# A new order of the steps inside an attention visit, on TensorE and on VectorE

**Trace summary.** One profiled execution on the slowest core, in us unless ns is written; L12 is line 12 of the kernel. 1 busy time (PEld: TensorE's weight loads), 2 busy tenths in 40 slices (PEclk: granted clock), 3 DMA queues, 4 the chain that ended last, 5 costly groups with the idle time before them and its releaser, 6 DMA issues.

```text
span 973.5 us, 23670 instructions
## 1 busy us (share of the span) xinstructions
PE 953.5 (98%) x9958; PEld 902.2 (93%) x9958; DVE 620.1 (64%) x1223; ACT 398.8 (41%) x794; POOL 395.4 (41%) x295
## 2 busy tenths in 40 slices
PE   6999999999999999999999999999999999999996
PEld 6999999999999999899999999999998788788896
DVE  6467667667676766738932226467667867877635
ACT  7522324242424234325432233432227757865423
POOL 2265445454545444512244441442105534445343
PEclk9999999999999999999999999999999989999999
DMA  9521222313131313333233323321113223333104
GB/s 364 185 67 54 83 70 67 91 45 113 46 91 45 91 46 113 110 113 100 81 131 131 131 87 114 88 88 44 44 45 94 68 65 94 98 102 84 37 30 145
DMA packets 52921, 89.96 MB, mean 92 GB/s; under 512 B 15720, under 2 KB 34760, under 8 KB 52688
## 3 DMA queue, kind: packets, MB, share of 16 engines
q1 hardware_dynamic: 52528, 88.10, 28.2%
q10 hardware_dynamic: 288, 0.35, 0.1%
HBM read 70.80 MB, written 17.64 MB: 91 GB/s over the span
## 4 chain that ended last, share of the span: by engine, by line
PE 95%; DVE 2%; ACT 1%; issue 1%; DMA 0%; SPq 0%; DVEq 0%; ACTq 0%
PE G L1732 67%; PE G L2039 8%; PE R L1801 3%; PE R L1732 2%; PE R L1970 2%; PE R L1984 2%; PE R L1823 1%; PE R L1812 1%; PE R L1826 1%; PE R L2014 1%; PE R L2004 1%; PE R L1763 1%; PE R L1776 1%; DVE SP L1570 0%; PE R L1832 0%
## 5 line engine op out<-in xcount | busy, mean ns | idle before, releaser
L1732 PE MATMUL G<-XH,WH 128*128 128x344 f32 x1160 | 375.4, 326 | 7.5 <-ACT XH L963 7.5
L1732 PE MATMUL G<-XL,WH 128*128 128x344 f32 x1160 | 370.7, 322 | 1.5 <-DVE XL L1350 0.8
L1732 PE MATMUL G<-XH,WL 128*128 128x344 f32 x744 | 235.5, 320 | 0.0
L1732 PEld LDWEIGHTS G<-XH,WH 128*128 128x128 f32 x1160 | 218.7, 189 | 14.9 <-issue 12.3
L1732 PEld LDWEIGHTS G<-XL,WH 128*128 128x128 f32 x1160 | 218.3, 189 | 4.6 <-issue 3.2
L711 POOL TENSOR_TENSOR WL<-WR,WH 128x1024 fp32r<-128x1024 f32 x40 | 103.0, 2574 | 183.2 <-ACT WH L864 183.2
L1732 PEld LDWEIGHTS G<-XH,WL 128*128 128x128 f32 x744 | 139.7, 188 | 0.0
L1732 PE MATMUL G<-XL,WL 128*128 128x344 f32 x416 | 133.4, 321 | 0.0
L797 POOL TENSOR_TENSOR SP<-SP,small 128x1024 f32<-128x1024 f32 (+1 forms) x32 | 57.2, 1789 | 116.1 <-DVE small L1581 116.1
L745 POOL TENSOR_TENSOR K<-K,FP 128x512 f32<-128x512 f32 x48 | 66.6, 1388 | 73.7 <-PE R L1801 52.5
L864 ACT ACTIVATE WH<-WR 128x1024 fp32r<-128x1024 f32 x58 | 61.2, 1055 | 78.5 <-PE G L1732 52.6
(11 more groups left out here) (279 smaller groups left out, 1747.5 us busy)
## 6 DMA issues: line engine op xcount, KB each, us to landing
WR<-w SPq DMA_DIRECT2D x58, 512.0 KB, 3.9
A<-x SPq DMA_DIRECT2D x8, 516.0 KB, 7.2
FG<-head_scales SPq DMA_DIRECT2D x8, 516.0 KB, 3.6
RESO<-x SPq DMA_DIRECT2D x8, 516.0 KB, 4.5
h_spill<-H SPq DMA_DIRECT2D x8, 516.0 KB, 3.0
gate_spill<-EV SPq DMA_DIRECT2D x24, 172.0 KB, 2.1
RES<-h_spill SPq DMA_DIRECT2D x24, 172.0 KB, 2.5
SS<-states SPq DMA_DIRECT2D x8, 512.0 KB, 5.9
```

The lines of the kernel that those rows point to most:

```text
L1732: return nc.tensor.matmul(U[unit_bank(NU * n + i)][:, 0:TU], w[:, n % 3, k, :], x[:, seg(i)], start=(k == 0 and p == 0), stop=(k == KT - 1 ...
```

**Timings so far.**

| what | value |
|---|---|
| time, median of 3 runs | 975.35 us (973.83 to 975.71) |
| the profiled execution: its time | 975.35 us |
| the profiled execution: its span | 973.5 us |
| busy, share of the span: TensorE | 98% |
| busy: VectorE, ScalarE, GpSimd | 64%, 41%, 41% |
| mean granted TensorE clock, share of full | 0.994 |
| chain that ended last: share of TensorE | 95% |

**Computes.**

```python
def _sink_attention(q, k, v, mask, sinks):
    scale = ATT_HEAD_DIM ** -0.5
    s = jnp.einsum('bnqkgd,bnskd->bnkgqs', q.astype(F32), k.astype(F32)) * scale
    valid = mask[None, :, None, None]
    s = jnp.where(valid, s, MASK_VALUE)
    sink = sinks.astype(F32)[None, None, :, :, None, None]
    m = jnp.maximum(jnp.max(s, axis=-1, keepdims=True), sink)
    p = jnp.where(valid, jnp.exp(s - m), 0.0)
    denom = jnp.sum(p, axis=-1, keepdims=True) + jnp.exp(sink - m)
    return jnp.einsum('bnkgqs,bnskd->bnqkgd', p / denom, v.astype(F32))
...
    o = o.reshape(B, T, ATT_Q_DIM)
    y = (o * jax.nn.silu(gate.astype(F32))).astype(h.dtype) @ w_out
    return h + y
```

**Modification.** In each step TensorE does the turning of visit s first, then the scores of s + 2, then the values of s - 1, and then its part of the projection. In the visits with two banks the half blocks come before the full ones. VectorE multiplies the output by the gate after the minima, no longer before the late copy. ScalarE's and GpSimd's programs stay as they are.

```diff
--- before.py
+++ after.py
@@ -1629,12 +1629,12 @@
         for s in range(-3, NQ + 1):
             if 0 <= s + 1 < NQ:
                 denominators(s + 1)
-            if 0 <= s - 1:
-                gate_output(s - 1)
             if 0 <= s < NQ:
                 copy_late(s)
             if 0 <= s + 2 < NQ:
                 minima(s + 2)
+            if 0 <= s - 1:
+                gate_output(s - 1)
             for g in range(NU * (HP - BG_FIRST)):
                 if GATE_END[g] == s:
                     gate_raw2(N_B2 + g // NU, g % NU)
@@ -1995,7 +1995,7 @@
             if two_banks(q):
                 if q == Q_TWO:
                     pe.wait_ge(d_done, 1)
-                for near in range(2):
+                for near in (1, 0):
                     for u in range(2):
                         kb = u ^ near
                         ks = slice(64 * kb ^ 64, (64 * kb ^ 64) + 64) if near else slice(0, P)
@@ -2005,7 +2005,7 @@
                                 (R[4], G[2])[u][rows, 0:P].rearrange("p (j w) -> p j w", j=2),
                                 VP[ks, nb - 1 + kb, rows],
                                 turned(kb)[ks, :, v, u],
-                                start=not near, stop=bool(near))
+                                start=bool(near), stop=not near)
                 ins.then_inc(pv_done, 1)
                 return
             for kb in blocks:
@@ -2059,14 +2059,14 @@
             ins.then_inc(sums_done, 1)
 
         for s in range(-3, NQ):
+            if s >= 0:
+                turn(s)
+            if 0 <= s + 2 < NQ:
+                scores(s + 2)
+            if s == 1:
+                pe.wait_ge(vp_done, 2)
             if s >= 1:
                 values(s - 1)
-            if s >= 0:
-                turn(s)
-            if s == 0:
-                pe.wait_ge(vp_done, 2)
-            if 0 <= s + 2 < NQ:
-                scores(s + 2)
             if s < 16:
                 gates_part(gates_fill(s - 1) if s > -3 else 0, gates_fill(s))
             else:
```

**After the run.** The kernel now needs 1.0% more time.

The changed kernel takes 985.02 us (median of 6 runs, 984.68 to 987.22) against 975.34 us (973.83 to 977.25) beside it: a ratio of 1.0104, 95% interval 1.0089 to 1.0119. It is 9.7 us slower. The profiled execution has a span of 982.7 us against 973.5 us.

The account below looks back on a forecast made before the run. TensorE was taken to set the pace, one visit every 5.5 us. Its gain of 3 us, 3 us lost to the loop and 1 us to turning first summed to about +1 us: 976.5 us, range 970.5 to 981.5.

Parts of the forecast that it names:

- the two-engine loop: VectorE and ScalarE from visit 17 on: output and slice cut come between minima and exponentials, 5.7 us a turn against 5.05.
- The length of a turn: Denominators, copy and minima, subtraction, output, cut, exponentials and handovers on VectorE and ScalarE: 5.7 us in sum.
- the sum of the loop's new waits: Over 13 visits from visit 17: 5 to 6 us, plus 2 us from weight cuts, less about 2.5 us of slack.
- weight cuts: Cuts of weights in the same place of ScalarE's program as the slice cut: 2 us more of waits.
- slack: Time the other engines have to spare beside TensorE, about a microsecond; about 2.5 us taken off the new waits.
- the gain on TensorE: One or two fewer tile-height changes a visit: 0.1 to 0.25 us each visit, some 3 us in 17 visits.
- turning first: TensorE asks for the normalised probabilities 1 us earlier, costing about 1 us around visits 16 to 18.
- the shorter late visits: TensorE visits of about 5.2 to 5.3 us from visit 17; only loop time over today's 5.5 us counted, about 3 us.

**Why the prediction was wrong.**

It gave 976.5 us, 1 us more than before, with 981.5 us as the upper end; the time was 985.02 us, 9.7 us more.

**The main cause is the two-engine loop, and it was named.** Moving the output multiply behind the minima on VectorE puts the output and ScalarE's slice cut, which waits for it, between the minima and the exponentials of every visit from step 17 on. With that move alone the kernel took 986.26 us, against 975.26 us before; with the move and a slice cut that comes after the exponentials instead it took 976.77 us; with the move taken back, and TensorE's new order kept, 975.29 us. In the changed kernel ScalarE waited 39.0 us at the cut from 835 to 925 us, where it waited 8.5 us before.

**The length of a turn was right.** The forecast was 5.7 us a turn against 5.2 to 5.3 us that TensorE needs for a visit in its new order; the traces show 5.73 us in the steady visits (893.78 to 899.51) against 5.28 us with TensorE's new order alone, and 5.45 us before.

**The failed step: the sum of the loop's new waits.** The forecast was 5 to 6 us over 13 visits, 2 us more from weight cuts in the same place of ScalarE's program, less 2.5 us of slack: about 5 us. Measured were 9.7 us, which is 985.02 us less the 975.29 us of the kernel with TensorE's new order and VectorE's old one. In the traces of these two, 10.1 us arise between the turning of step 18 and that of step 31 (77.93 against 67.84 us), and these are the loop's 13 visits; the changed kernel's trace had begun them 0.85 us ahead, for another reason (last section). They can be estimated from the rows: 13 turns at 5.73 - 5.28 us are 5.9 us, as forecast; the weight cuts push the exponentials back by 0.5 us in three steps and by 1.0 us in a fourth, 2.6 us where 2 was forecast; and 1.6 us more come from other work of ScalarE in step 17, which the forecast left out. That is 10.1 us without any slack taken off: by this estimate the slack was worth nothing.

The kernel before shows why, in its turning of step 19 and then in that of step 28:

```profile
846.15 1.90 POOL L797 TENSOR_TENSOR SP<-SP,small 128x1024 f32<-128x1024 f32 x1 [1.90 <-DVE small L1581]
...
848.16 0.71 PE L1984 MATMUL R<-ident,SP 64*128 64x64 f32 x16
...
892.17 1.90 POOL L797 TENSOR_TENSOR SP<-SP,small 128x1024 f32<-128x1024 f32 x1 [2.62 <-DVE small L1581]
...
896.81 0.72 PE L1984 MATMUL R<-ident,SP 64*128 64x64 f32 x16
```

In step 19 the normalised probabilities are ready at 848.05 us and the turning starts at 848.16: 0.1 us to spare. In step 28 it is 2.7 us (894.07 to 896.81). The slack was real late in the stage and absent at its start, where the loop meets its heaviest step; and once each turn is longer than TensorE's visit, no new slack can build up. Step 17 of the changed kernel, timeline of all engines:

```profile
842.93 0.16 DVE L1575 TENSOR_TENSOR small<-small,sink 128x4 f32<-128x4 f32 x1
843.01 0.42 DVE L1602 TENSOR_TENSOR A<-R,SGR 128x256 f32<-128x256 f32 x1
...
843.47 0.42 ACT L1125 ACTIVATE XL<-A 128x256 fp32r<-128x256 f32 x1 [4.19 <-DVE A L1602]
843.79 1.33 ACT L1147 ACTIVATE XL<-A 128x1376 fp32r<-128x1376 f32 x1
...
845.03 0.48 ACT L1086 ACTIVATE EV<-EV 128x344 f32<-128x344 f32 x1
...
845.41 0.50 ACT L1108 ACTIVATE SP<-SP,small 128x256 f32<-128x256 f32 x1
...
848.06 1.90 POOL L797 TENSOR_TENSOR SP<-SP,small 128x1024 f32<-128x1024 f32 x1 [0.52 <-DVE small L1581]
...
850.01 0.72 PE L1984 MATMUL R<-ident,SP 64*128 64x64 f32 x16 [1.93 <-POOL SP L797]
```

ScalarE stands idle for 4.19 us at the slice cut. Then come the cut of a whole tile (L1147, 1.33 us) and an exponential for the gates (L1086, 0.48 us), before the exponentials of the visit. They start at 845.41 us, 2.5 us after the minima's end (the small subtraction at 842.93 follows it); before the change the same work ran during the minima, and the exponentials started at 843.27 us. The next turning waits 1.93 us. The weight cuts do the same on a smaller scale. The last loop but one, in which two of them follow the slice cut:

```profile
908.46 0.42 ACT L1125 ACTIVATE XL<-A 128x256 fp32r<-128x256 f32 x1 [2.77 <-DVE A L1598]
908.78 1.13 ACT L876 ACTIVATE WH<-WR 128x512 fp32r<-128x512 f32 x2
...
909.82 0.49 ACT L1108 ACTIVATE SP<-SP,small 128x256 f32<-128x256 f32 x1
```

They push the exponentials back by a further 1.04 us. Steps 29 and 30 of TensorE took 6.77 + 6.25 us against 5.44 + 4.64 before, 2.9 us more; of it the weight cuts make about 1.5, and the rest is the turn itself, longest against a step in which TensorE has only 4.64 us of work.

**The second miss: the gain on TensorE was counted where it can't be had.** The forecast was an estimated 0.1 to 0.25 us a visit, some 3 us before the loop begins; the traces show nothing (step 16 at 830.25 us with TensorE's new order alone, 830.22 before). The gain needs half blocks, which begin with visit 11: steps 2 to 4, with full blocks alone, took 16.14 us in the new order and 16.11 us in the old. Four visits with half blocks have their values done before step 16, in steps 12 to 15, and even these took 20.77 against 20.86 us, because step 14 is longer in the new order (5.22 against 4.98 us); why was not traced. In the late visits the size was right, 5.28 us instead of 5.45, but there the two-engine loop sets the pace, and a faster TensorE only waits longer.

Term by term, against the kernel before: TensorE's gain ahead of the loop was forecast at -3 us and was 0; turning first at +1, and was +1.5; the loop at +5, and was +9.7; and the shorter late visits, which the forecast took off the loop when it counted only the part over today's 5.5 us, at -2, and were -1.45. The terms on TensorE's side cancelled, at 975.29 us for its new order alone. More than half of the 8.7 us by which the forecast was off lies in the loop, and most of the rest in the gain.

**What to carry to other kernels.**

When an operation is moved behind another in one engine's program, look for the consumer of its result on the other engines and for what stands behind that consumer there: the wait is handed on to everything after it in that program, needed or not. Write such a loop out as a sum and compare it with the pace of the busiest engine, first in the steps that carry extra work, and read the slack off in those steps too: here there was 0.1 us of it where the loop began and 2.7 us nine steps later. If a late result must feed an engine that has urgent work, put the consumer behind the urgent work: here one call moved on ScalarE, with its follower on GpSimd a step later, brought back 8.25 us of 9.7.

**What the runs showed of the hardware.**

A change of tile shape costs TensorE time, and the place of the half blocks decides whether one is paid. TensorE's timeline for one visit, in the kernel before and then with the new TensorE order alone ("64*64" is the tile, rows by columns):

```profile
810.97 0.88 PE L1970 MATMUL R<-KNEG,A 64*64 64x192 f32 x16
811.78 0.43 PE L1732 MATMUL G<-XH,WH 128*128 128x344 f32 x1
```

```profile
810.13 0.88 PE L1970 MATMUL R<-KNEG,A 64*64 64x192 f32 x16
810.83 0.28 PE L2004 MATMUL R<-PT,VP 64*64 64x128 f32 x2
...
811.16 0.44 PE L2004 MATMUL R<-PT,VP 128*64 128x128 f32 x4
```

From the first score to what follows it takes 0.81 us when the next tile is 128*128 (810.97 to 811.78), and 0.70 us when it is 64*64 like the scores (810.13 to 810.83). The Trainium skill, page "TensorEngine Tiling (Array Packing)", section "Key Properties", says that a change of tiling mode drains TensorE; these rows agree, and put what is saved at 0.11 us for this change. No run separates the drain from what else differs between the two neighbours.

The granted clock of TensorE fell in the kernels that waited most. In the changed kernel it was 0.83 of full speed from 850 to 860 us, behind waits of 1.55 and 1.93 us, and with the VectorE half alone 0.83 from 840 to 850 us, around a wait of 2.40 us. The kernel before, the one with TensorE's new order alone and the one with the cut behind the exponentials, whose longest wait there was 1.54 us, show 1.00 in both stretches. Of the two levels, 2.4 and 1.2 GHz, it was the lower one from 852 to 854 us in the changed kernel (0.50). Step 19 of that kernel took 6.83 us without a wait of TensorE inside it, at a mean clock of 0.75; with TensorE's new order alone the same work took 5.27 us at 1.00. Little of that was paid: the normalised probabilities for the next turning were ready only at 856.21 us, 0.6 us before TensorE came to it (856.84), and the turning after it started as soon as GpSimd was done (862.81 and 862.86). The lower clock moved 0.6 us from step 20 into step 19 and left the loss to the loop.

From 780 to 810 us the clock was 0.89 in the traces of these same three kernels, and 0.94 in those of the changed kernel and of the VectorE half alone, without a wait of TensorE in that stretch. Steps 9 and 10 took 18.1 to 18.2 us in the three and 16.7 us in the two. That is more than the 0.85 us by which the changed kernel's trace is ahead at step 16, so the lead is this, not the change.
